# One block of a depthwise convolution summed on VectorE instead of TensorE, with every transpose on TensorE and a later store of the bf16 weights

## The chip, the cores and the metric

The kernel runs on all 8 cores of one Trainium2 chip, two sequences of 2048 tokens per core, with no exchange between cores. The metric is the device time of the slowest core in microseconds. Each core has TensorE (PE, with its weight loads as PEld), VectorE (DVE), ScalarE (ACT), GpSimd (POOL), SyncE (SP, which here only issues DMAs) and 16 DMA engines that serve the queues of all issuers.

## The reference, cut to what matters

```python
h = rms_norm(x, norm_g)                       # x: (16, 2048, 1024)
proj = h @ w_in                               # one combined projection, 9232 columns
(c_val, c_gate, c_z, q, k, v, g_lr, g_r, m_conv, m_gla) = jnp.split(proj, IN_SPLITS, axis=-1)
# branch A: u = c_val * sigmoid(c_gate); causal depthwise convolution of 31 taps, + bias;
#           LayerNorm over the 1024 channels, silu, times silu(c_z), @ w_conv_out
y_conv = conformer_conv_branch(c_val, c_gate, c_z, conv_w, conv_b, ...)
# branch B: gated linear attention in chunks, 4 heads, keys 128 wide, values 256 wide
log_a = log_sigmoid(g_lr @ gate_w2 + gate_b) / 16
o = rms_norm(gla_chunked(q, k, v, log_a), gla_norm_g)
y_gla = (o * silu(g_r)) @ w_gla_out
y = sigmoid(m_conv) * y_conv + sigmoid(m_gla) * y_gla
out = rms_norm(x + y @ w_out, final_g)
```

## The kernel before, in words

A core works through 8 tiles of 512 tokens, called tile 0 to tile 7 here. All weights are cut into 96 units of 128 x 1024 elements, and every tile uses all 96 in one order: GLU gate and value (units 0 to 15, in pairs), values V (16 to 23), convolution (24 to 31), queries and keys (32 to 39), output gate GR (40 to 47), silu gates CZ (48 to 55), merge gates MC (56 to 63), then the two branch outputs and the merge gate of the GLA branch mixed (64 to 87), and the output projection (88 to 95). Activations lie channels on partitions, 512 tokens along the free dimension; one unit is 8 matmuls of 128 x 512, accumulated in one bank of PSUM.

The order of the work is written out by hand, one program for each engine; engines meet at semaphores, and a program never runs ahead of a wait in it.

Weights. In the input they are float32. A "fresh" load (POOL, `fetch`, line 1165) reads 512 KB of float32 and writes 256 KB of bf16 into a slot of `wn` (16 slots, unit g in slot g % 16). In the first `TE` = 3 tiles each unit is stored once as bf16 in DRAM by SP (`store_weights`, line 1349); later tiles load it from there with SP (`load_weights`, line 1325). `stored_in` says in which tile: 0 for units 0 to 31 and the GLA outputs, tile 1 or 2 for the others. A slot is loaded anew when TensorE is done with the unit in it (`unit_done`) and its store has landed. The eight units of the GLA output projection come in tile 0 as float32 through a staging buffer `wf` and are scaled by `gla_norm_g` and cast by DVE and ACT (`casts`). POOL's fetches stand at fixed places of its program: between its last subtraction of the LayerNorm means and the copy of the state for the next chunk (line 1224) there is none.

Convolution. Channels are computed in eight blocks c. DVE writes the GLU result of a block to `u` (line 908); SP shifts it with four DMAs into `u4` (line 1365), so that 32 rows hold 4 shifted copies; TensorE sums the taps with 32 matmuls of 128 x 32 against a diagonal weight (line 421), four at a time side by side. In tile 0 DVE builds these weights (line 885) into slots, and they are stored like the others. ACT reads each block's sum twice (lines 767 and 776: value and square), DVE casts it (line 959), and TensorE sums over channels (`conv_sums`, line 434): pairs 0, 1 and 2 after blocks 2, 4 and 6, pair 3 (blocks 6 and 7) after the first query unit.

Transposes. x is transposed before each tile (32 blocks of 128 x 128, line 366), k four times 4 (line 461), the attention output four times 8 (line 496). TensorE does this for x up to tile 3 and for k and the attention output in tiles 0 to 2; from then on SP issues DMA transposes, and TensorE's stream has none.

## Time and profile before

| | us |
|---|---|
| time before, median of 3 runs (1510.97 to 1512.93) | 1511.94 |
| the profiled execution, its own time | 1507.56 |
| span of its slowest core (core 0) | 1506.0 |
| spans of the 8 cores | 1495.5 to 1506.0 |
| PE busy in the span | 1439.4 |
| DVE / ACT / POOL busy | 695.7 / 618.8 / 458.5 |
| mean granted TensorE clock, core 0 | 0.991 |

The span runs from the first to the last instruction of a core. A busy time is a union of instruction spans, and the end of a matmul is modelled, so for TensorE the distance from one start to the next says what a group costs. A DMA share of 1 means that the packets' times fill all 16 engines; it can be a little above 1.

### The profile page before, as it was taken

To read this page: it belongs to the slowest core of one execution; us is meant where nothing else is said; L and a number is where in the kernel's file an instruction comes from. 1 tells how busy PE (TensorE), PEld (TensorE's weight loads), DVE (VectorE), ACT (ScalarE), POOL (GpSimd) and SP (SyncE) were. 2 spreads that over 40 slices of the span, in tenths; PEclk is the share of its full clock that TensorE was granted. 3 is DMA by queue.
4 is the path that set the end of the run, shared out by engine and by line. 5 is a ranking of instruction groups with operands and counts; after the bars stand their busy time and mean duration, and the time that the engine had idled before them with its cause. 6 is when DMAs were issued, how large, how long until landed. Compare 5 with 4: busy or idle time off the path is not lost.

```text
span 1506.0 us, 27903 instructions; the slowest of 8 cores (1495.5 to 1506.0 us)
## 1 busy us (share of the span) xinstructions
PE 1439.4 (96%) x8720; PEld 677.6 (45%) x8720; DVE 695.7 (46%) x1050; ACT 618.8 (41%) x1089; POOL 458.5 (30%) x649
## 2 busy tenths in 40 slices
PE   3988989999899999999999999999999999999997
PEld 1433534445444454444444454444544444444543
DVE  2535535364253653535535454435535355354533
ACT  2434534455234552445333453325424453334521
POOL 5026441254421544104331232203331043212313
PEclk9998999999999999999999999999999999999999
DMA  9996999969989799895968669595786759686571
GB/s 209 270 228 100 219 226 299 232 117 210 235 272 257 184 236 234 284 298 148 254 187 288 194 179 282 153 317 146 218 246 228 240 157 244 190 295 190 153 225 64
DMA packets 223230, 327.88 MB, mean 218 GB/s; under 512 B 67952, under 2 KB 100848, under 8 KB 223088
## 3 DMA queue, kind: packets, MB, share of 16 engines
q1 hardware_dynamic: 198176, 280.73, 61.1%
q0 software_dynamic: 24912, 45.36, 19.2%
q8 instruction: 76, 1.25, 0.3%
q14 instruction: 66, 0.54, 0.1%
HBM read 281.97 MB, written 41.94 MB: 215 GB/s over the span
## 4 chain that ended last, share of the span: by engine, by line
PE 82%; DMA 7%; issue 3%; POOL 2%; SPq 2%; ACT 1%; DVE 1%; POOLq 0%; DVEq 0%; ACTq 0%
PE ps_pb L352 45%; PE ps_pb L401 13%; PE ps_pb L534 7%; PE ps_pb L421 7%; PE ps_pb L515 6%; DMA sb_wn<-w 4%; DMA w_b<-sb_wn 2%; SPq L1365 1%; DMA sb_U<-x 1%; PE ps_pb L477 1%; PE ps_pb L486 1%; PE ps_pb L474 1%; POOL sb_U L1276 1%; POOL sb_wn L1165 1%; SPq L1349 1%
## 5 line engine op out<-in xcount | busy, mean ns | idle before, releaser
L352 PE MATMUL ps_pb<-sb_hT,sb_wn 128*128 128x512 bf16 x3072 | 693.7, 380 | 8.1 <-DMA sb_wn<-w 6.6
L352 PEld LDWEIGHTS ps_pb<-sb_hT,sb_wn 128*128 128x128 bf16 x3072 | 297.3, 98 | 361.7 <-issue 21.2
L401 PE MATMUL ps_pb<-sb_wn,sb_hT 128*128 128x512 bf16 x1024 | 231.6, 385 | 12.4 <-DMA sb_wn<-w 6.1
L1276 POOL TENSOR_TENSOR sb_U<-sb_U,sb_FP 128x512 f32<-128x512 f32 x64 | 91.9, 1455 | 289.3 <-DVE sb_FP L967 288.8
L401 PEld LDWEIGHTS ps_pb<-sb_wn,sb_hT 128*128 128x128 bf16 x1024 | 100.1, 99 | 137.9 <-issue 23.5
L1165 POOL DMA_DIRECT2D sb_wn<-w x173 | 95.8, 563 | 170.6 <-PE ps_pb L401 68.9
L515 PE MATMUL ps_pb<-sb_big,sb_wn 128*128 128x512 bf16 x512 | 122.6, 383 | 9.7 <-DMA sb_wn<-w 9.7
L1238 POOL TENSOR_TENSOR sb_yb<-sb_FP 128x512 bf16<-128x512 f32 x64 | 81.1, 1269 | 156.2 <-DVE sb_FP L1046 156.2
L1224 POOL TENSOR_SCALAR sb_Rbf<-sb_Tst,sb_gar 128x256 bf16<-128x256 f32 x128 | 75.3, 604 | 162.0 <-DVE sb_Tst L1014 161.9
L352 PE MATMUL ps_pb<-sb_big,sb_wn 128*128 128x512 bf16 x512 | 120.0, 383 | 2.3 <-DVE sb_wn L875 2.1
L421 PE MATMUL ps_pb<-sb_big,sb_wn 128*32 128x512 bf16 x2048 | 116.4, 380 | 0.0
L534 PE MATMUL ps_pb<-sb_wn,sb_yb 128*128 128x512 bf16 x512 | 113.0, 379 | 0.0
L821 ACT ACTIVATE sb_FP<-ps_pb 128x512 f32<-128x512 f32 x64 | 38.0, 594 | 156.5 <-PE ps_pb L352 156.5
L743 ACT ACTIVATE sb_FP<-ps_pb 128x512 f32<-128x512 f32 x64 | 38.1, 597 | 140.8 <-PE ps_pb L352 140.7
L895 DVE SCALAR_TENSOR_TENSOR sb_hb<-sb_xa,sb_ssx,sb_Gn 128x1024 bf16<-128x1024 f32 x30 | 38.5, 1285 | 118.9 <-POOL sb_ssx L1211 115.5
L908 DVE SCALAR_TENSOR_TENSOR sb_u<-sb_FP,ps_pb 128x512 bf16<-128x512 f32 x64 | 43.8, 685 | 102.3 <-PE ps_pb L352 91.8
L976 DVE TENSOR_TENSOR sb_U<-sb_U,sb_FP 128x512 f32<-128x512 f32 x64 | 84.0, 1350 | 10.6 <-POOL sb_U L1276 10.6
L1014 DVE SCALAR_TENSOR_TENSOR sb_Tst<-sb_Tst,sb_gar,ps_pb 128x256 f32<-128x256 f32 x128 | 53.0, 477 | 74.5 <-PE ps_pb L486 74.5
L1046 DVE SCALAR_TENSOR_TENSOR sb_FP<-sb_FP,ps_pb 128x512 f32<-128x512 f32 x64 | 43.9, 686 | 84.3 <-PE ps_pb L352 84.2
L515 PEld LDWEIGHTS ps_pb<-sb_big,sb_wn 128*128 128x128 bf16 x512 | 49.6, 98 | 68.2 <-issue 12.0
L421 PEld LDWEIGHTS ps_pb<-sb_big,sb_wn 128*32 128x32 bf16 x2048 | 56.1, 97 | 52.1 <-issue 5.3
L352 PEld LDWEIGHTS ps_pb<-sb_big,sb_wn 128*128 128x128 bf16 x512 | 50.2, 98 | 64.1 <-issue 4.8
(108 smaller groups left out, 1441.0 us busy)
## 6 DMA issues: line engine op xcount, KB each, us to landing
sb_wn<-w_b SPq DMA_DIRECT2D x579, 256.0 KB, 4.2
sb_wn<-w POOLq DMA_DIRECT2D x173, 256.0 KB, 10.6
sb_big<-sb_u SPq DMA_DIRECT2D x256, 135.0 KB, 3.7
w_b<-sb_wn SPq DMA_DIRECT2D x96, 256.0 KB, 8.1
sb_U<-x SPq DMA_DIRECT2D x34, 512.0 KB, 6.2
out<-sb_U SPq DMA_DIRECT2D x32, 512.0 KB, 7.2
sb_xa<-x SPq DMA_DIRECT2D x30, 512.0 KB, 5.2
sb_wf<-w SPq DMA_DIRECT2D x8, 512.0 KB, 8.1
```

The lines of the kernel that those rows point to most:

```text
L352: i = e.matmul(pb[b][:], lhsT=wap[:, kc * 128:(kc + 1) * 128], rhs=src[:, kc, :], start=(kc == 0), stop=(kc == 7))
L401: i = e.matmul(pb[b][:], lhsT=hT[:, t % 2, kc, s * 128:(s + 1) * 128], rhs=wap[:, (kc % 2) * 512:(kc % 2) * 512 + 512], start=(kc == 0), s ...
L421: i = e.matmul(pb[b][32 * g:32 * g + 32, :], lhsT=wap[:, g * 256 + j * 32:g * 256 + j * 32 + 32], rhs=u4[:, c, g, 4 * j:4 * j + 512], star ...
L515: i = e.matmul(pb[b][:], lhsT=wap[:, kc * 128:(kc + 1) * 128], rhs=aconv[:, kc, :], start=(kc == 0), stop=(kc == 7))
L534: i = e.matmul(pb[b][:], lhsT=yb[:, kc, s * 128:(s + 1) * 128], rhs=wap[:, (kc % 2) * 512:(kc % 2) * 512 + 512], start=(kc == 0), stop=(kc ...
L976: e.tensor_tensor(out=U1[:, c, :], in0=U1[:, c, :], in1=FP[:, RS, :], op=ALU.mult).then_inc(d_lm, 1)
L1014: e.scalar_tensor_tensor(out=Tst[:, h, :], in0=Tst[:, h, :], scalar=gar[:, h, s:s + 1], in1=pb[2 + h // 2][:, (h % 2) * 256:(h % 2) * 256 ...
L1046: e.scalar_tensor_tensor(out=FP[:, c % 4, :], in0=FP[:, c % 4, :], scalar=1.0, in1=pb[b][:], op0=ALU.add, op1=ALU.mult).then_inc(d_wgo, 1)
L1165: e.dma_start(out=slot(g), in_=w_f[g % N_U]).then_inc(s_wq[W.slot[g]], 16)
L1224: e.tensor_scalar(out=Rbf[:, j % 2, h, :], in0=Tst[:, h, :], scalar1=gar[:, h, s:s + 1], scalar2=1.0, op0=ALU.mult, op1=ALU.mult).then_inc ...
L1238: e.tensor_tensor(out=yb[:, c, :], in0=FP[:, 4 + c % 4, :], in1=FP[:, c % 4, :], op=ALU.add).then_inc(g_yb, 1)
L1276: e.tensor_tensor(out=U1[:, c, :], in0=U1[:, c, :], in1=FP[:, MU, :], op=ALU.subtract).then_inc(g_ln, 1)
```

## The change

It does six things.

1. Block 0 of the convolution is now the last 128 channels, kept in plain order, and summed on DVE: 31 taps into two float32 accumulators and one addition (`taps_of`, 32 instructions of 128 x 512 in every tile), dealt out over the GLU, V and convolution stages by `GLU_TAPS`, `VALUE_TAPS`, `CONV_TAPS`. TensorE sums 7 blocks (`N_PE`). In ACT's program the block is c = 7, after block 6, and its two reads now take the accumulator in SBUF. SP shifts 7 blocks instead of 8.
2. All transposes are TensorE's in every tile; SP's DMA transposes go, and ACT empties their PSUM bank in every tile.
3. `gla_norm_g` is applied where ACT empties the transposed attention output (two instructions for one), so staging and casts go; these 8 units are fresh loads of POOL.
4. 22 slots, dealt out over the units that are loaded; look-ahead of POOL 20 instead of 14, of SP 22 instead of 16.
5. Stores over five tiles: tile 0 stores units 32 to 63, tiles 1 to 4 the other loaded units, in the pattern 3, 2, 1, 3, 2, 4, 3 over the unit's number.
6. In tile 0 the convolution's weights are built in `U1` and stored from there, seven stores behind the shifts on SP; ACT's first write to `U1[c]` waits for the stores of blocks 0 to 3, or 4 to 6. POOL gets four more places to fetch at, before the attention.

```diff
-XBAR = 3
-XBAR_X = 4
-NB = 16
-NS = 3
-LEAD = 3
+NB = 22
+N_PE = 7
-TE = 3
+TE = 5
 def stored_in(u):
-    return (1, 2, 2)[LATE.index(u) % 3] if u in LATE else 0
+    return 0 if U_Q(0) <= u < U_WCO(0) else (3, 2, 1, 3, 2, 4, 3)[u % 7]
+GLU_TAPS = (0, 1, 1, 1, 2, 2, 2, 2)
+VALUE_TAPS = (1, 1, 1, 1, 1, 2, 1, 2)
+CONV_TAPS = (2, 2, 2, 2, 2, 1, 0, 0)
...
 # ScalarE
             def o_evict(t, s):
-                if t >= XBAR:
-                    return
                 q.wait_ge(p_ot, nth(t, 4, s))
-                e.activation(out=agla[:, :, s * 128:(s + 1) * 128], in_=pb6[:].rearrange("p (c t) -> p c t", c=8),
-                             func=AF.Copy).then_inc(a_ot, 1)
+                ov = pb6[:].rearrange("p (h k t) -> p h k t", h=4, k=2)
+                av = agla[:, :, s * 128:(s + 1) * 128].rearrange("p (h k) t -> p h k t", k=2)
+                for k in range(2):
+                    i = e.activation(out=av[:, :, k, :], in_=ov[:, :, k, :], func=AF.Copy, scale=pp[:, 24 + k:25 + k])
+                i.then_inc(a_ot, 1)
...
-                    q.wait_ge(p_cm, nth(t, 8, c))
+                    if c < N_PE:
+                        q.wait_ge(p_cm, nth(t, N_PE, c))
+                        summed = pb[conv_bank(c)][:]
+                    else:
+                        q.wait_ge(d_tp, nth(t, 32, 31))
+                        summed = acc[:, 0, :]
                     if t > 0:
                         q.wait_ge(s_out[c // 2], 16 * t)
+                    else:
+                        q.wait_ge(s_cs[c // 4], 16 * (4, N_PE - 4)[c // 4])
...
 # VectorE
+            def taps_of(t, first, count):
+                for k in range(first, first + count):
...
+                    if k < 2:
+                        e.tensor_scalar(out=acc[:, k, :], in0=u[:, 0, k:k + 512], scalar1=tapd[:, k:k + 1],
+                                        scalar2=1.0, op0=ALU.mult, op1=ALU.mult).then_inc(d_tp, 1)
+                    elif k < KTAPS:
+                        q.wait_ge(d_tp, nth(t, 32, k - 2))
+                        e.scalar_tensor_tensor(out=acc[:, k % 2, :], in0=u[:, 0, k:k + 512],
+                                               scalar=tapd[:, k:k + 1], in1=acc[:, k % 2, :],
+                                               op0=ALU.mult, op1=ALU.add).then_inc(d_tp, 1)
+                    else:
+                        q.wait_ge(d_tp, nth(t, 32, 30))
+                        e.tensor_tensor(out=acc[:, 0, :], in0=acc[:, 0, :], in1=acc[:, 1, :],
+                                        op=ALU.add).then_inc(d_tp, 1)
...
 # GpSimd
-            fetch(0, 0)
+            fetch(0, 0, NB)
...
+                for i in range(0, 8, 2):
+                    fetch(t, U_GR(0) + i)
                 for s in range(4):
                     if s < 3:
                         state_bf16(t, s + 1)
...
 # SyncE
+            def store_conv(c):
+                q.wait_ge(d_bc, c + 1)
+                e.dma_start(out=w_b[U_CONV(c)], in_=conv_rows(c)).then_inc(s_cs[c // 4], 16)
...
                 load_weights(t, U_V(0))
-                shift(t, 7)
-                for uid in range(U_V(0), U_CZ(0)):
+                shift(t, N_PE - 1)
+                for uid in range(U_V(0), U_CONV(0)):
                     load_weights(t, uid)
-                    if uid == U_GR(0):
-                        k_transpose(t)
+                if t == 0:
+                    for c in range(N_PE):
+                        store_conv(c)
+                for uid in range(U_CONV(0), U_CZ(0)):
+                    load_weights(t, uid)
```

## Rows read from the trace of the kernel before

**Rows 1.** The page: busy us and share of the span of the engines.
```profile
PE 1439.4 (96%) x8720; PEld 677.6 (45%) x8720; DVE 695.7 (46%) x1050; ACT 618.8 (41%) x1089; POOL 458.5 (30%) x649
```

**Rows 2.** Busy time by tile: stretch, us, engines' busy, clock, DMA share, GB/s.
```profile
28.00:241.60 213.60, 193.37 (x1149) 88.56 (x1150) 98.75 (x141) 91.81 (x154) 76.31 (x119) 0.96 0.97 212
241.60:432.92 191.32, 183.21 (x1138) 87.04 (x1136) 87.41 (x130) 82.02 (x143) 73.91 (x114) 0.99 0.92 216
432.92:617.37 184.45, 180.84 (x1137) 86.89 (x1136) 85.62 (x130) 81.80 (x143) 63.34 (x95) 1.00 0.89 236
...
1145.04:1320.91 175.87, 175.87 (x1057) 82.53 (x1056) 82.97 (x130) 72.42 (x131) 44.89 (x58) 1.00 0.75 220
1320.91:1506.00 185.09, 174.36 (x1044) 81.89 (x1042) 83.55 (x130) 63.59 (x119) 45.49 (x53) 0.98 0.60 187
```

**Rows 3.** TensorE in order of time, tile 2: transposes between units.
```profile
524.16 0.39 PE L461 MATMUL ps_pb<-sb_identb,sb_ks 128*128 128x128 bf16 x4
524.39 5.34 PE L352 MATMUL ps_pb<-sb_hT,sb_wn 128*128 128x512 bf16 x24
...
534.78 0.61 PE L496 MATMUL ps_pb<-sb_identb,sb_big 128*128 128x128 bf16 x8
535.22 3.62 PE L352 MATMUL ps_pb<-sb_hT,sb_wn 128*128 128x512 bf16 x16
```

**Rows 4.** TensorE in order of time, tile 5: end of the convolution.
```profile
1023.48 1.91 PE L421 MATMUL ps_pb<-sb_big,sb_wn 128*32 128x512 bf16 x32
1025.32 1.90 PE L352 MATMUL ps_pb<-sb_hT,sb_wn 128*128 128x512 bf16 x8
1027.15 0.40 PE L434 MATMUL ps_pb<-sb_sgr,sb_onesb 128*32 128x512 bf16 x4
```

**Rows 5.** ScalarE in order of time, tile 5: the last block's two reads.
```profile
1025.50 0.69 ACT L767 ACTIVATE sb_U<-ps_pb,sb_pp 128x512 f32<-128x512 f32 x1 [0.68 <-PE ps_pb L421]
1026.08 0.68 ACT L776 ACTIVATE sb_sgr<-ps_pb,sb_pp 128x512 bf16<-128x512 f32 x1
```

**Rows 6.** Groups by line on VectorE: count, busy us, mean ns, idle before.
```profile
L976 DVE TENSOR_TENSOR sb_U<-sb_U,sb_FP 128x512 f32<-128x512 f32 x64 | 84.0, 1350 | 10.6 <-POOL sb_U L1276 10.6
...
L1059 DVE SCALAR_TENSOR_TENSOR sb_U<-sb_U,sb_ssx,sb_Gf 128x1024 f32<-128x1024 f32 x32 | 40.9, 1282 | 12.7 <-POOL sb_ssx L1247 12.4 <-issue 0.3
```

**Rows 7.** Tile 0 by stage (first query at 91.25), columns as in rows 2.
```profile
28.04:77.60 49.56, 46.66 (x228) 20.07 (x232) 24.96 (x33) 17.17 (x21) 5.61 (x11) 1.00 1.07 258
77.60:91.25 13.65, 13.65 (x252) 6.74 (x243) 3.67 (x8) 8.85 (x14) 2.31 (x6) 1.00 1.01 220
91.25:130.00 38.75, 26.96 (x111) 9.95 (x108) 23.06 (x21) 11.60 (x16) 22.43 (x30) 0.88 1.07 198
130.00:150.00 20.00, 20.00 (x104) 9.90 (x103) 5.93 (x13) 10.02 (x23) 6.89 (x13) 0.88 0.27 37
```

**Rows 8.** DMA queues on the page: packets, MB, share of 16 engines.
```profile
q1 hardware_dynamic: 198176, 280.73, 61.1%
q0 software_dynamic: 24912, 45.36, 19.2%
```

**Rows 9.** The shift DMAs of line 1365, issued in 30 to 60 us.
```profile
L1365 SPq DMA_DIRECT2D sb_big<-sb_u x14: 541/670/3517, 34.7 to 57.0; - x14
...
DMA to landing us min/median/max: 8.6/14.8/20.0
```

**Rows 10.** The same line, issued in 70 to 78 us.
```profile
L1365 SPq DMA_DIRECT2D sb_big<-sb_u x9: 542/605/943, 69.5 to 76.8; - x9
...
DMA to landing us min/median/max: 3.1/4.5/5.9
```

**Rows 11.** The bf16 stores of line 1349, issued in 77 to 95 us.
```profile
L1349 SPq DMA_DIRECT2D w_b<-sb_wn x14: 319/354/970, 77.6 to 93.8; - x14
...
DMA to landing us min/median/max: 7.0/13.7/17.2
```

**Rows 12.** TensorE in order of time, tile 0: start of the convolution.
```profile
76.41 5.37 PE L421 MATMUL ps_pb<-sb_big,sb_wn 128*32 128x512 bf16 x96
```

More of the change, by code:

```diff
@@ L88, in __init__, with at @@
             last[sl] = g
-            if self.fresh[g] and is_gla(g % N_U):
-                k = len(staged)
-                self.stage[g], self.stage_use[g] = k % NS, k // NS + 1
-                self.engine[g] = "A" if k % 2 else "D"
-                casts[self.engine[g]] += 1
-                self.cast[g] = casts[self.engine[g]]
-                staged.append(g)
-            elif not self.built[g]:
-                way = (sl, self.fresh[g])
-                landed[way] = landed.get(way, 0) + 1
-                self.land[g] = landed[way]
+            way = (sl, self.fresh[g])
+            self.land[g] = landed[way] = landed.get(way, 0) + 1
             if self.keep[g]:
                 stored[sl] = self.store_no[g] = len(self.store_no)
-        self.staged = staged
-        self.stored_at = {g % N_U: g for g in range(n) if self.keep[g]}
+        self.stored_at = {g % N_U: g for g in self.seq if self.keep[g]}
+    def at(self, t, uid):
+        g = t * N_U + uid
+        return g if g < 0 else len([x for x in self.seq[:g] if x < g])
 class Queue:
@@ L618, in scalar_program @@
             next_bank = turn.next
-            turn_cast = {"next": 0}
-            def casts(t, uid):
-                while turn_cast["next"] < len(W.staged) and W.staged[turn_cast["next"]] <= t * N_U + uid + LEAD:
-                    g = W.staged[turn_cast["next"]]
-                    turn_cast["next"] += 1
-                    if W.engine[g] != "A":
-                        continue
-                    if W.prev[g] is not None:
-                        q.wait_ge(*unit_done(W.prev[g] // N_U, W.prev[g] % N_U))
-                    if W.stores_before[g] is not None:
-                        q.wait_ge(*store_done(W.stores_before[g]))
-                    q.wait_ge(s_wf[W.stage[g]], 16 * W.stage_use[g])
-                    q.wait_ge(c_pp, 16)
-                    for k in range(2):
-                        i = e.activation(out=by_half(slot(g), k), in_=by_half(wf[:, W.stage[g], :], k), func=AF.Copy,
-                                         scale=pp[:, 24 + k:25 + k])
-                    i.then_inc(a_wc, 1)
             def x_squares(t, s):
@@ L1154, in fetch @@
             def fetch(t, uid, lead=NB - 2):
-                while fetched[0] < EARLY and fetched[0] < t * N_U + uid + lead:
-                    g = fetched[0]
+                while fetched[0] < W.early and fetched[0] < W.at(t, uid) + lead:
+                    g = W.seq[fetched[0]]
                     fetched[0] += 1
-                    if not W.fresh[g] or g in W.stage:
+                    if not W.fresh[g]:
                         continue
```

241 lines of the change are left out of this document (69 added, 172 removed).

## The prediction

> **What bounds the kernel now.** I read the page first, then the busy times cut at the start of each tile, then TensorE's timeline inside a tile of each sort, and last the DMAs of tile 0. The page says that TensorE is busy for 1439.4 of 1506.0 us [rows 1]; no other engine passes 46%. Cut by tile [rows 2], the reader is to see two regimes. From tile 3 on TensorE has no idle time at all: a tile is 175.87 us long and 175.87 us busy, at full clock, with the DMA engines at 0.75. There only TensorE's own instructions count, and each one added or removed moves the time one for one. Tiles 0, 1 and 2 take 213.6, 191.3 and 184.5 us with a DMA share of 0.97, 0.92 and 0.89. They carry the same units plus the transposes that later tiles give to DMA, and they wait for weights. So the change is worth two sums of opposite sign: what it does to TensorE's stream in eight tiles, and how much of the early waiting it removes.
>
> **TensorE's stream.** A group of 4 transposes takes 524.39 - 524.16 = 0.23 us of the stream, one of 8 takes 535.22 - 534.78 = 0.44 us [rows 3]. A tile has 4 groups of 4 for k, 4 of 8 for the attention output and 4 of 8 for the next x: 0.9 + 1.8 + 1.8 = 4.5 us. Check: tile 2 has them, and 175.87 + 4.5 = 180.4 leaves 4.1 us of its 184.45 for waits [rows 2]. The change adds 4.5 us to each of tiles 3 to 6 and 2.7 us to tile 7, which has no next x. One block of the convolution is 32 matmuls, 1025.32 - 1023.48 = 1.84 us with the switch to the next shape, about 1.76 without it [rows 4]; I take 1.76 off every tile.
>
> **A wait that the change adds in every tile.** Before, the last block leaves TensorE at 1025.3, ACT reads it at 1025.50 and 1026.08 [rows 5], and the channel sums of pair 3 start at 1027.15, with one query unit between [rows 4]; the square is ready at 1026.76, 0.4 us early. In the new program ACT reads block 6 when TensorE leaves the convolution, and block 7, which TensorE never computed, still comes behind it: four reads 0.58 us apart instead of two. Counted from the convolution's end, the last starts at 0.18 + 3 x 0.58 = 1.92 and ends at 2.6 us; with 0.1 us for reading SBUF and the semaphore the sums can start at 2.7 instead of 1.83. That stops TensorE for 0.9 us (0.5 to 1.3), and the query units queued behind the wait stop with it. Everything after it (mean, variance, the scaling on DVE and POOL) moves by the same amount and holds nothing new.
>
> A tile of the late sort is then 175.87 + 4.5 - 1.76 + 0.9 = 179.5 us: +3.6 in each of tiles 3 to 6, +1.8 in tile 7, together +16.3 us.
>
> **VectorE.** The 32 new instructions are 128 x 512 with float32 in SBUF. The nearest row has 1024 elements in 1282 ns [rows 6], so 0.6 to 0.65 us each, 20 us a tile. DVE is busy 83 of 176 us [rows 2], and the taps stand where it is idle: 11 in the GLU stage (27.6 us long), 10 in V (13.8 us, six evictions of 0.7), 11 in the convolution, at most 2 x 0.6 + 0.43 in 1.8 us per block. The last sum is finished at block 5, ahead of ACT's turn. I cost this at nothing; below zero it can't go, as DVE does nothing less in the late tiles. The dear end is the other row: 1350 ns for a tensor_tensor that runs beside POOL's [rows 6]. POOL's arithmetic stands after the means, behind the last tap, so I take the first row. In tile 0 DVE also builds 7 weights (1.2 us each) in the V stage, 18 us of work in 14; 4 us late there, behind the wait below. ACT's second eviction instruction (0.6 for 0.6, with one more start) and its evictions in tiles 3 to 7 stand where they stand in tile 2, which shows no wait for them.
>
> **The DMAs of tile 0.** Prices: 19.2% of 1506 us over 173 fresh loads is 1.67 us each; 61.1% over 280.7 MB is 3.3 us per MB, so 0.86 for a plain load or store, 0.45 for a shift, 1.72 for 512 KB of x [rows 8]. Tile 0 before: 80 fresh, 8 staged, 40 stores, 32 shifts, 12 loads of x or residual, 5 us of constants and 16 plain loads for tile 1 make 236 us; at a share of 1.04 while busy, plus 15 us in which the engines idle at 130 to 150 (share 0.27, [rows 7]), that is 243, and tile 1 starts at 241.6. The budget holds. That idle stretch is POOL's: it has no place to fetch between its last subtraction and the state. The new places and slots fill it, in tile 1 too. After: 88 fresh, 39 stores, 28 shifts, the same x and constants: 147 + 34 + 13 + 21 + 5 = 219 us, or 211 at 1.04, and no such hole.
>
> What speaks against it is the order. Shifts issued while POOL's queue is full land 14.8 us later, up to 20.0 [rows 9]; those issued when POOL stood at waits for stores land after 4.5 us [rows 10]; stores in a crowd take 7.0 to 17.2 [rows 11]. After the change POOL issues 22 fresh loads at once, then one per finished unit, with no store to wait for: 45 by 75 us. SP's 28 shifts and, behind them, 7 stores of convolution weights share the engines with them all the way. By rows 8 the work issued until 77 us is 45 x 1.67 + 28 x 0.45 + 7 x 0.86 + 12 for x and constants = 106 us, so the last of it lands near 104. ACT may not write `U1[0]` before stores 0 to 3 are down: at best 70 + 13.7 = 84 us, at worst 104. I take 100, near the worst: they stand last but three on a queue beside a full one, and a queue beside a full one is what rows 9 show. The Trainium skill, "DMA: Bandwidth & Descriptors", section "Queues, rings and completion order", says that each engine "round-robins between the queue rows it has work for, at *packet* granularity"; all these transfers have 128 rows, so each of SP's would pass together with one fresh load. By that rule alone store 3 would be down at 34.7 + 28 x (0.45 + 1.67) + 4 x (0.86 + 1.67) = 104 us and tile 1 would start at 241; by the landings of rows 11 alone it is 84, and 229. The 14.8 us of rows 9 against the 4.5 of rows 10 speak for the rule.
>
> TensorE enters the convolution at 76.4 [rows 12]; it can run blocks 0 to 3 and then has no bank: it stands from about 83 to 101.5. The first query comes at 107 instead of 91.3 [rows 7]. From there a tile needs 119.7 us without transposes (from 1025.32 to the next tile at 1145.0, [rows 2, 4]), so 125 with them and the 0.9: 232. The clock fell to 0.88 after the waits of before, 7 us of lost speed in 59 us [rows 7]; a pause of 18 us should do the like, and I add 5. Tile 1 then starts at 237 instead of 241.6: -4.6 us, bounds -15 (stores at 84, then DMA-bound at about 229) and +5.
>
> **Tiles 1 to 3.** Floor 179.5. Before, the first 24 units of tile 1 were plain loads (21 us); now they are fresh: 40 + 13 for shifts + 7 for the outputs + 3 for stores = 63 us of DMA beside 41 us of TensorE. The longer look-ahead covers most, I leave 4.5 us of waits (0 to 12): 184.0, or -7.3. Tile 2: fresh loads 48 (37 before), stores 16 (37 before), 2.5 us of waits instead of 4.1 (0 to 6): 182.0, -2.4. Tile 3 has 32 fresh loads and 24 stores where it had none: 132 us of DMA at share 0.75, + 26 + 21 - 15 for the transposes = 164 of 180, 1 us of waits.
>
> **Sum** in the profiled execution's terms: -4.6 - 7.3 - 2.4 + 1.0 + 16.3 = +3.0 us, 1509.0 us of span and 1510.6 with the 1.6 around it. The median of the runs is 4.4 above this execution, so 1511.94 + 3.0 = 1514.9.
>
> **Rivals.** (a) *The stores are not starved.* They land as in rows 11, TensorE waits 1 to 3 us, and the filled hole pays: tile 0 is DMA-bound at 229, 8 us better than forecast, tile 1 gives 0 to 3 of it back: 1507, down to 1500. For it: SP's transfers are small. Against: rows 9. Chance 0.27. (b) *ACT's extra pair costs nothing*, because ACT gets ahead or TensorE's next unit covers it: 8 x 0.9 = 7.2 less, 1507.7. Against: rows 4 and 5 show only 0.4 us of slack. Chance 0.11. (c) *The queue stays crowded*: in tiles 1 to 3 POOL now fetches in the GLU stage, shifts lag 15 to 20 us, and blocks 4 to 6 of the convolution wait 3 to 5 us in each, with tile 0 at its worst: +14, so 1529. Decides where a shift's lag passes the 14 us of the V stage plus the blocks ahead of it. Chance 0.17. (d) *The taps run at 1350 ns*: 31 x 0.7 = 22 us more per tile, the sum is late by some 5 us in each: +40, 1555. Against: POOL idle there. Chance 0.07.
>
> **How the numbers follow.** The forecast has 0.38, between 1508 and 1521. 0.2% (3 us) is about what a measurement of this kernel can tell from no change. Faster: (a) 0.22, (b) 0.08, forecast 0.02, together 0.32. Same: 0.05 + 0.03 + 0.16 = 0.24. Slower: forecast 0.20, (c) 0.17, (d) 0.07, together 0.44. The range 1499 to 1530 takes in (a) to (c) and leaves out (d) and the tails, 0.15 to 0.2.
>
> **What would show it.** Late tiles of 179.5 us, all busy but for one gap of 0.9 us, ahead of the pair-3 sums and released by ACT's square of the last block; 1792 convolution matmuls instead of 2048; no wait of TensorE for a tap. In tile 0, a gap before block 4 of the convolution, behind ACT's read of block 0 waiting for a store; no DMA share under 0.5 at 130 to 150; a start of tile 1 near 237. I am wrong in sign if tile 1 starts before 232, or if the gap ahead of the sums is missing.

## The result and the profile after

The changed kernel takes 1524.89 us (median of 4 runs, 1523.78 to 1525.83), the kernel before 1512.43 (4 runs, 1510.97 to 1513.00): a ratio of 1.0084, with a 95% interval of 1.0066 to 1.0101. It is slower by 12.5 us. Runs in which the cores of one die showed a lower granted clock and a longer span are left out of all medians and ratios here. The profiled execution took 1525.83 us, with a span of 1523.6 on its slowest core (core 4); the other cores lie between 1509.3 and 1522.2. The forecast for that execution was 1510.6, so the profile has 15.2 us to account for; the median of the runs was missed by 10.0, because the profiled execution of before lay 4.4 under its median and this one lies 0.9 above.

The page, lines that answer to [rows 1] and [rows 8]:

```profile
PE 1435.8 (94%) x8689; PEld 692.7 (45%) x8832; DVE 842.4 (55%) x1297; ACT 666.2 (44%) x1169; POOL 492.1 (32%) x704
...
q1 hardware_dynamic: 136224, 245.64, 50.1%
q0 software_dynamic: 32832, 59.78, 25.0%
```

The span is 17.6 us longer. By this page TensorE is busy for 3.6 us less than before and idle for 87.8 us instead of 66.6, but the page lists 8689 matmuls for 8832 weight loads: 143 matmul records are missing on this core, and their time counts as idle. On core 3, where none is missing, TensorE is busy for 1444.4 of 1522.2 us, 5.0 more than before, and idle for 77.8. Cut by tile (stretch, length, busy us of PE, PEld, DVE, ACT and POOL, granted clock, DMA share, GB/s), as in [rows 2]:

```profile
27.58:240.50 212.92, 185.50 (x1099) 87.48 (x1118) 109.82 (x164) 87.02 (x150) 87.79 (x147) 0.95 0.98 200
240.50:428.78 188.28, 180.90 (x1088) 86.87 (x1105) 103.53 (x162) 83.36 (x147) 74.14 (x112) 0.98 0.87 198
428.78:615.20 186.42, 179.40 (x1086) 86.39 (x1103) 103.38 (x162) 82.85 (x147) 68.60 (x101) 0.99 0.88 217
615.20:800.20 185.00, 178.53 (x1089) 86.15 (x1106) 103.76 (x162) 83.40 (x147) 58.57 (x83) 1.00 0.82 226
800.20:979.58 179.38, 177.60 (x1087) 86.29 (x1104) 103.60 (x162) 83.09 (x147) 47.91 (x63) 1.00 0.70 214
...
1338.31:1523.60 185.29, 174.53 (x1044) 83.92 (x1059) 103.97 (x162) 70.33 (x131) 45.71 (x53) 0.99 0.51 165
```

Against [rows 2] tile 0 is 0.7 us shorter and tile 1 3.0, tile 2 is 2.0 us longer, tile 3 9.1 (it was a late tile of 175.9), tiles 4 to 6 3.5 each and tile 7 0.2: 18.1 us, less 0.4 for the earlier start. Core 0, from which [rows 2] come, had the longest tile 0 of its execution: 213.4 us in TensorE's timeline, against 201.8 to 209.9 on the other seven cores. The medians of the eight cores, before and after, are 206.1 and 210.7 us for tile 0, 190.8 and 185.7 for tile 1, 185.3 and 186.6 for tile 2, 176.2 and 182.9 for tile 3. So core against core tile 0 did not shrink but grew by 4.6 us, and the 0.7 us above are the difference between two slowest cores.

Tiles 4 to 6 are alike and 179.4 us long, 0.1 off the forecast. The miss is ahead of them. Against the forecast, tile 1 starts 3.5 us late (240.5 instead of 237), and tiles 1, 2 and 3 take 188.3, 186.4 and 185.0 us instead of 184.0, 182.0 and 180.5: 4.3 + 4.4 + 4.5 = 13.2 us. Tile 7 gives back 1.6 of it, the late tiles 0.3: 14.8, and the span is 14.6 over the forecast 1509.0. (In tile 7 TensorE's part grew from 174.4 to 176.3 us, as forecast; the tail behind its last matmul shrank from 10.7 to 9.0 us, for a reason that is not shown.) Tiles 1 to 3 take 8.9, 7.0 and 5.6 us more than the floor of 179.4, 21.5 in sum, where 8 were forecast. Of these, 13.8 are waits for shifts and 1.4 for fresh weights; a granted clock of 0.98 and 0.99 in tiles 1 and 2 is, by an estimate from these rows, worth 5 to 6. Which waits those are, the view of TensorE's waits over the whole span names (what it waited for; us, count, longest):

```profile
PE ps_pb L406 <- DVE sb_sgr L893: 20.4, 2, 20.2
...
PE ps_pb L393 <- DMA sb_big<-sb_u: 13.8, 7, 4.2
PE ps_pb L338 <- ACT sb_hT L596: 8.0, 3, 5.5
PE ps_pb L406 <- ACT sb_sgr L720: 5.2, 8, 0.8
PE ps_pb L373 <- DVE sb_vT L881: 2.8, 4, 1.4
```

The first is one stall in tile 0. The second is the convolution (L393) waiting seven times for a shift DMA, all in tiles 1 to 3. The fourth is the forecast gap ahead of the pair-3 sums, once in each of eight tiles.

The stall of tile 0, in TensorE's order of time; it answers to [rows 12]:

```profile
77.85 5.36 PE L393 MATMUL ps_pb<-sb_big,sb_U 128*32 128x512 bf16 x96
...
103.36 0.62 PE L406 MATMUL ps_pb<-sb_sgr,sb_onesb 128*32 128x512 bf16 x4 [20.15 <-DVE sb_sgr L893]
103.74 5.97 PE L393 MATMUL ps_pb<-sb_big,sb_U 128*32 128x512 bf16 x64
```

After three blocks it stands for 20 us at the sums of pair 0, which need DVE's cast of what ACT reads. ACT's first read of a block:

```profile
100.16 0.69 ACT L711 ACTIVATE sb_U<-ps_pb,sb_pp 128x512 f32<-128x512 f32 x1 [21.55 <-DMA w_b<-sb_U]
```

It waited 21.55 us for the stores of the convolution's weights and ran at 100.16; the forecast had 100. The busy times by stage show the idle stretch (5.36 busy of 25.51) and what it did to the granted clock afterwards, 0.90; the stretch 130 to 150 is the one whose DMA share was 0.27 in [rows 7]. The fourth line cuts the time anew, and the fifth is POOL's fetches on the page:

```profile
77.85:103.36 25.51, 5.36 (x97) 2.50 (x97) 9.61 (x15) 3.80 (x7) 1.59 (x3) 0.70 1.09 287
103.36:130.00 26.64, 25.75 (x213) 11.70 (x216) 18.92 (x29) 12.71 (x18) 9.24 (x12) 0.90 0.68 183
130.00:150.00 20.00, 18.04 (x95) 8.90 (x95) 11.31 (x11) 11.16 (x23) 10.80 (x15) 1.00 1.02 215
...
110.00:130.00 20.00, 19.11 (x141) 8.70 (x136) 14.48 (x22) 10.94 (x15) 9.24 (x12) 1.00 0.59 133
...
L1085 POOL DMA_DIRECT2D sb_wn<-w x228 | 126.3, 568 | 99.8 <-DVE sb_FP L901 40.5
```

So while the hole of 130 to 150 is gone, there is another ahead of it: the share is 0.59 at 110 to 130. The stall holds up everything behind the channel sums, DVE's means (L901) too; POOL's program stands at its wait for them for 40.5 us, up to 120.6, and fetches nothing meanwhile (25.2 us in the first experiment below, which has no stall).

And the landings: the shifts of tile 0 issued in 60 to 80 us, then the seven stores of convolution weights behind them, then the shifts of tile 2 (count: shortest, median and longest time of an issue, and when; below it the time to the landing). They answer to [rows 9 to 11]:

```profile
L1281 SPq DMA_DIRECT2D sb_big<-sb_u x10: 604/1440/4034, 59.4 to 75.5; - x10
...
DMA to landing us min/median/max: 19.2/20.4/22.7
...
L1265 SPq DMA_DIRECT2D w_b<-sb_U x7: 407/1380/3859, 79.2 to 89.8; - x7
...
DMA to landing us min/median/max: 11.3/15.0/16.0
...
L1281 SPq DMA_DIRECT2D sb_big<-sb_u x28: 530/604/2967, 447.9 to 482.6; - x28
...
DMA to landing us min/median/max: 2.3/3.5/12.5
```

In tile 0 the queue is as crowded as forecast. In tile 2 it is not: a shift lands 3.5 us after its issue. It is *issued* late. SP's own waits in 428 to 490 us:

```profile
SPq L103 <- DMA w_b<-sb_wn: 16.0, 4, 8.4
SPq L103 <- DVE sb_U L993: 8.3, 3, 5.5
```

SP stands for 16.0 us at weight loads whose slot is still being stored, and for 8.3 at the output stores of the tile before. In the kernel before the same stretch of SP (432 to 490) shows no wait for a weight store, 1.7 us for the output stores and 12.7 for slots that TensorE's convolution still used. Its program is in order, so the shifts behind these stand too. SP's timeline, start of tile 2 (428.78) and the last shifts, with TensorE's wait for one of them (a second view, in the fence below it):

```profile
437.86 9.86 SPq L1249 DMA_DIRECT2D sb_wn<-w_b  x2
447.92 3.46 SPq L1281 DMA_DIRECT2D sb_big<-sb_u  x4
...
480.72 2.50 SPq L1281 DMA_DIRECT2D sb_big<-sb_u  x4
```

```profile
486.75 3.06 PE L393 MATMUL ps_pb<-sb_big,sb_wn 128*32 128x512 bf16 x32 [3.02 <-DMA sb_big<-sb_u]
```

The first shifts leave 19.1 us into the tile, the last four 51.9. In the kernel before, whose tile 2 starts at 432.92 [rows 2], the same view has:

```profile
440.71 3.62 SPq L1365 DMA_DIRECT2D sb_big<-sb_u  x4
...
468.61 3.14 SPq L1365 DMA_DIRECT2D sb_big<-sb_u  x4
```

That is 7.8 and 35.7 us into the tile, with a block more to shift.

**Two theories** come out of this. Theory 1: the stall of tile 0 is the buffer that the convolution's weights share with ACT's output, and the crowded queues are only how it is paid. Theory 2: the waits of tiles 1 to 3 are SP's look-ahead of 22: it puts loads, whose slot is not yet free, ahead of the shifts. The rivals are that POOL's full queue does both, that the taps on DVE do it, or that the new choice of stores and fetches costs more than it brings.

### The profile page after: what moved, and what is told of

Same layout as the page of the kernel before. It is cut to its first block, busy times and chain, and to the rows that moved or that the text cites. A ratio compares the mean times of both kernels' runs of the same rounds, so it can differ in the third digit from the quotient of the medians.

```text
span 1523.6 us, 28459 instructions; the slowest of 8 cores (1509.3 to 1523.6 us)
## 1 busy us (share of the span) xinstructions
PE 1435.8 (94%) x8689; PEld 692.7 (45%) x8832; DVE 842.4 (55%) x1297; ACT 666.2 (44%) x1169; POOL 492.1 (32%) x704
## 4 chain that ended last, share of the span: by engine, by line
PE 79%; SPq 8%; DMA 7%; issue 2%; ACT 2%; DVE 1%; POOL 1%; POOLq 0%; ACTq 0%; DVEq 0%
PE ps_pb L324 44%; PE ps_pb L373 10%; PE ps_pb L480 7%; PE ps_pb L499 6%; SPq L1281 5%; PE ps_pb L393 4%; DMA w_b<-sb_wn 4%; SPq L1249 1%; PE ps_pb L338 1%; DMA w_b<-sb_U 1%; PE ps_pb L461 1%; DMA sb_U<-x 1%; PE ps_pb L444 1%; PE ps_pb L447 1%; PE ps_pb L453 1%
## 5 line engine op out<-in xcount | busy, mean ns | idle before, releaser
L373 PE MATMUL ps_pb<-sb_wn,sb_hT 128*128 128x512 bf16 x1001 | 224.7, 379 | 7.3 <-DVE sb_vT L881 2.8
L836 DVE SCALAR_TENSOR_TENSOR sb_big<-sb_u,sb_tapd,sb_big 128x512 f32<-128x512 bf16 x232 | 164.0, 744 | 0.0
L1085 POOL DMA_DIRECT2D sb_wn<-w x228 | 126.3, 568 | 99.8 <-DVE sb_FP L901 40.5
L480 PE MATMUL ps_pb<-sb_big,sb_wn 128*128 128x512 bf16 x488 | 118.5, 379 | 1.3
L324 PE MATMUL ps_pb<-sb_big,sb_wn 128*128 128x512 bf16 x504 | 117.9, 379 | 0.4
L393 PE MATMUL ps_pb<-sb_big,sb_wn 128*32 128x512 bf16 x1568 | 93.2, 392 | 13.8 <-DMA sb_big<-sb_u 13.8
L958 DVE SCALAR_TENSOR_TENSOR sb_big<-ps_pb,sb_sso,sb_sgr 128x256 bf16<-128x256 f32 x128 | 53.1, 477 | 53.8 <-POOL sb_sso L1153 52.0
L986 DVE SCALAR_TENSOR_TENSOR sb_U<-ps_pb,sb_U 128x512 f32<-128x512 f32 x64 | 43.4, 689 | 70.1 <-PE ps_pb L499 70.1
L499 PEld LDWEIGHTS ps_pb<-sb_wn,sb_yb 128*128 128x128 bf16 x512 | 49.4, 98 | 62.5 <-issue 4.9
L324 PEld LDWEIGHTS ps_pb<-sb_big,sb_wn 128*128 128x128 bf16 x512 | 50.1, 98 | 60.4
```

What stands on the lines that cost most here:

```text
L324: i = e.matmul(pb[b][:], lhsT=wap[:, kc * 128:(kc + 1) * 128], rhs=src[:, kc, :], start=(kc == 0), stop=(kc == 7))
L373: i = e.matmul(pb[b][:], lhsT=hT[:, t % 2, kc, s * 128:(s + 1) * 128], rhs=wap[:, (kc % 2) * 512:(kc % 2) * 512 + 512], start=(kc == 0), s ...
L393: i = e.matmul(pb[b][32 * g:32 * g + 32, :], lhsT=wap[:, g * 256 + j * 32:g * 256 + j * 32 + 32], rhs=u4[:, c, g, 4 * j:4 * j + 512], star ...
L480: i = e.matmul(pb[b][:], lhsT=wap[:, kc * 128:(kc + 1) * 128], rhs=aconv[:, kc, :], start=(kc == 0), stop=(kc == 7))
L499: i = e.matmul(pb[b][:], lhsT=yb[:, kc, s * 128:(s + 1) * 128], rhs=wap[:, (kc % 2) * 512:(kc % 2) * 512 + 512], start=(kc == 0), stop=(kc ...
L836: e.scalar_tensor_tensor(out=acc[:, k % 2, :], in0=u[:, 0, k:k + 512], scalar=tapd[:, k:k + 1], in1=acc[:, k % 2, :], op0=ALU.mult, op1=AL ...
```

## The experiments

Each is the changed kernel with the edit shown, unless another base is named, and what was expected was written before each run. They ran on three chips, each beside runs of the kernel before. Chip A, 1513.76 us for the kernel before (19 runs): the convolution's rows, the POOL queue, SP's look-ahead, and the first transposes by DMA. Chip B, 1513.06 (7): both edits together, POOL's places, the block put back, the sums later. Chip C, 1517.45 (18): the old stores, the cut taps, and the last two kernels. On chip C cores 4 to 7 had a granted clock of about 0.985 and cores 0 to 3 of about 0.995, so its kernels are compared by ratios, and their tiles are read on cores 0 to 3. Elsewhere a tile is that of the slowest core, unless a median of the eight cores is named.

**Other rows for the convolution's weights of tile 0** (theory 1).

```diff
         def conv_rows(c):
-            return U1[:, c, :].bitcast(BF16)
+            return (hT[:, 1, 2 * c:2 * c + 2, :] if c < 4 else yb[:, 2 * c - 8:2 * c - 6, :]).rearrange("p a t -> p (a t)")
...
-                    else:
-                        q.wait_ge(s_cs[c // 4], 16 * (4, N_PE - 4)[c // 4])
```

> The changed kernel (1524.9 us), with the convolution's weights of tile 0 built in the second half of hT (blocks 0 to 3) and in yb (4 to 6) instead of U1, so that ScalarE's first reads of the convolution no longer wait for their stores; the stores stay where they are on SyncE's queue. Theory 1 (the gate: TensorE stands 20.2 us in tile 0 because ScalarE waits for four stores that land at 100 us): the wait of the first channel sums goes from 20.2 to under 4 us; what is late next are the shifts of blocks 4 to 6, which land 20 us after issue, 5 to 10 us of waits; tile 0 is 8 to 12 us shorter, 1514 to 1518 us. Rival (tile 0 is bound by the sum of its transfers, whatever the order): the wait turns up in front of later weights and tile 0 stays at 210 to 213 us, 1523 to 1526 us.

1515.5 us, ratio 1.0012 (1.0000 to 1.0025), 9.4 us under the changed kernel. The waits for the stores stand instead where those rows are written next. TensorE's waits for DVE's cast (the longest is the last number), and the window of tile 0:

```profile
PE ps_pb L406 <- DVE sb_sgr L895: 4.4, 2, 4.2
```

```profile
27.70:225.40 197.70, 185.12 (x1116) 86.84 (x1117) 109.57 (x164) 86.89 (x150) 88.22 (x147) 0.99 1.07 215
```

The stall of 20.2 us is down to 4.2, and tile 0 is 15.2 us shorter (13.3 by the medians of the cores), at a DMA share of 1.07; at 110 to 130 the share is 1.06 instead of 0.59. Theory 1 holds. Tile 2 took 191.6 us instead of 186.4: a part of the gain is given back where theory 2 has its place (2.5 us over tiles 1 to 3 by the medians).

**A shorter POOL queue in tile 0** (the rival: the queue's depth).

```diff
-            fetch(0, 0, NB)
+            fetch(0, 0, 14)
...
-                    fetch(t, U_CV(c))
-                fetch(t, U_Q(0) + 1)
+                    fetch(t, U_CV(c), 14 if t == 0 else NB - 2)
+                fetch(t, U_Q(0) + 1, 14 if t == 0 else NB - 2)
```

> The changed kernel, with GpSimd's look-ahead in tile 0 at 14 units instead of 20 to 22 until the queries; nothing else. Theory 1b (SyncE's transfers are late because GpSimd's queue is always full): the shifts issued at 60 to 76 us land in under 12 us instead of 20.4, the conv-weight stores in under 10 instead of 15, and the first channel sums wait 8 to 14 us instead of 20.2; some of it comes back as waits for weights from 90 us on, so 1517 to 1524 us. Rival (the shifts' lag comes from the engines' total load, not from the other queue's depth): landing times within 2 us of the changed kernel's, the wait at 20 us and the time at 1525 to 1530.

1524.9 us, ratio 1.0080 (1.0059 to 1.0100): the same as without the edit. Landings of the same two groups as above, shifts and then stores:

```profile
L1281 SPq DMA_DIRECT2D sb_big<-sb_u x10: 589/1500/3785, 59.7 to 75.2; - x10
...
DMA to landing us min/median/max: 11.7/18.2/20.3
...
L1265 SPq DMA_DIRECT2D w_b<-sb_U x7: 392/572/1554, 78.7 to 84.8; - x7
...
DMA to landing us min/median/max: 6.7/7.9/8.4
```

The stores land after 7.9 us instead of 15.0, the stall is 11.4 us instead of 20.2, and tile 0 is 4 us shorter, which tiles 1 to 3 (190.1, 190.9, 183.0) of the slowest core give back; by the medians tile 0 is 2.6 shorter and the three 0.8 longer. The shifts, issued while POOL's queue was working in both kernels, lag nearly as before. The stores found it run dry: its share of the 16 engines is 65% in 76 to 84 us and 0.1% in 84 to 93. So here the depth of POOL's queue counted only where it emptied. The Trainium skill, "DMA: Bandwidth & Descriptors", section "Queues, rings and completion order", says that an engine takes turns between the queues that have work, a packet at a time. The trace agrees in that a shallower queue of POOL's left the lag of the shifts near 20 us (18.2). The time that the prediction works out by that rule for the last needed store, 104 us, stands against 100.16; its sum of all transfers gives 104 as well, so the rule is not singled out by it.

**A shorter look-ahead of SP** (theory 2). In the GLU stage of tiles 1 to 7, 16 units as before the change, not 22.

```diff
-            def load_weights(t, uid):
+            def load_weights(t, uid, lead=NB):
...
-                while loaded[0] < W.n and loaded[0] < at + NB:
+                while loaded[0] < W.n and loaded[0] < at + lead:
...
-                    load_weights(t, U_CV(c))
+                    load_weights(t, U_CV(c), NB if t == 0 else NB - 6)
```

> The changed kernel, with SyncE's look-ahead in the GLU stage of tiles 1 to 7 at 16 units instead of 22, so that fewer plain loads, each behind the landing of the store of its slot's last unit, stand ahead of the shifts in its program. Theory 2 (TensorE's 13.8 us of waits for shifts in tiles 1 to 3 come from SyncE standing at store waits before it issues them): the last shift of tile 2 is issued by 475 us instead of 483, the waits for shifts fall from 13.8 to under 4 us, the time to 1514 to 1518. Rival (the shifts land late because they share the engines with fresh loads): issue times earlier, landing times longer than the 3 us of now, waits 10 us or more, 1522 to 1526 us.

1513.52 us, ratio 1.0004 (0.9992 to 1.0016), 11.4 us under the changed kernel. TensorE's waits for shifts, then SP's timeline in tile 2:

```profile
PE ps_pb L393 <- DMA sb_big<-sb_u: 2.3, 2, 1.5
```

```profile
431.50 3.18 SPq L1281 DMA_DIRECT2D sb_big<-sb_u  x4
...
470.06 2.72 SPq L1281 DMA_DIRECT2D sb_big<-sb_u  x4
```

The waits for shifts fall from 13.8 to 2.3 us, tiles 1 to 3 are 179.6, 182.7 and 180.5 us, 542.8 in sum instead of 559.7, and tile 0 keeps its length (213.8) and its stall. By the medians of the cores the three take 540.3 us instead of 556.5. The shifts of tile 2 now land later after their issue, 6.0 us in the median instead of 3.5, but they leave earlier by more; SP's waits for weight stores in that tile fall from 16.0 to 6.0 us. Theory 2 holds: the 16.9 us are more than the 13.2 that the forecast missed in these tiles. That it is loads behind stores is shown for tile 2. In tile 1 of the changed kernel SP stands at them for 3.5 us only, and for 13.2 at the output stores, so for that tile the runs show that the length of the look-ahead decides, not by which wait.

**Both edits together**, the rows of the first and the look-ahead of the third:

```diff
-            return U1[:, c, :].bitcast(BF16)
+            return (hT[:, 1, 2 * c:2 * c + 2, :] if c < 4 else yb[:, 2 * c - 8:2 * c - 6, :]).rearrange("p a t -> p (a t)")
...
-                    load_weights(t, U_CV(c))
+                    load_weights(t, U_CV(c), NB if t == 0 else NB - 6)
```

> The changes of the runs e1 and e4 together: convolution weights of tile 0 outside U1 without ScalarE's wait for their stores, and SyncE's look-ahead of 16 in the GLU stage of tiles 1 to 7. Theories 1 and 2 name separate places (tile 0; tiles 1 to 3), so the gains of 9.4 and 11.4 us add: tile 0 near 198 us, tiles 1 to 3 at 179.5 to 183, 1502 to 1506 us, faster than the kernel before. Rival (both gains draw on the same transfers, what is taken from one is late in the other): 1510 us or more, with waits for weights in tile 1.

1501.24 us, ratio 0.9917 (0.9897 to 0.9936): faster than the kernel before by 0.8% and than the changed kernel by 1.7%. The two edits alone are worth 0.72% and 0.80%, so they about add up: by the median spans of the cores they are worth 11.9 and 16.8 us alone and 24.6 together. Its windows of tiles 0 and 1 (184.2 us instead of 188.3):

```profile
28.30:224.80 196.50, 184.29 (x1098) 87.19 (x1117) 109.53 (x164) 87.01 (x150) 88.07 (x146) 0.99 1.07 215
224.80:409.00 184.20, 178.22 (x1088) 85.90 (x1105) 103.59 (x162) 83.39 (x147) 74.14 (x112) 1.00 0.92 202
```

**What single parts are worth.** The new choice of stores, undone in this kernel of both edits:

```diff
-TE = 5
+TE = 3
...
-    return 0 if U_Q(0) <= u < U_WCO(0) else (3, 2, 1, 3, 2, 4, 3)[u % 7]
+    late = [x for x in range(U_Q(0), N_U) if not (64 <= x < 88 and G_ORDER[x - 64][0] == "go")]
+    return (1, 2, 2)[late.index(u) % 3] if u in late else 0
```

> Run e7 with the kernel before's choice of tiles for the stores (GLU, V and the GLA outputs in tile 0, the others in tiles 1 and 2), so 24 stores of 0.86 us of DMA stand in the GLU and V stages of tile 0 and the weights of those stages are plain loads from tile 1 on. Theory 7 (tiles 1 to 3 lose their time to fresh loads and stores around the GLU stage, tile 0 gains it): tile 0 is 6 to 12 us longer than e7's 197, with waits for shifts before the convolution's last blocks; tiles 1 and 3 are at 179.5 to 181 instead of 184 to 185; the sum within 4 us of e7, 1499 to 1505 us. Rival (the new choice is what makes tile 0 short): 1508 us or more. Rival (it never mattered once the conv weights were out of the way): tile 0 at 197 to 200 and 1493 to 1497 us.

1528.51 us, ratio 1.0060 (1.0035 to 1.0084), against 0.9917 with the new stores. The expected sum missed, and the first rival came: the new choice is what makes tile 0 short. Tile 0 is 211.2 us instead of 196.5, 14.7 more. TensorE waits in it for shifts (8.6 us, the longest 7.4) and for fresh loads (5.3), where the kernel of both edits shows 0.8 and none, and POOL stands for 52.9 us at slots whose store is not down. Tile 3 is at 179.5 us, as expected; tile 1 is at 183.4.

The four new places for POOL to fetch, undone in the first experiment's kernel:

```diff
-                for i in range(0, 8, 2):
-                    fetch(t, U_GR(0) + i)
```

> The kernel of run e1, without the four new places at which GpSimd fetches between its last subtraction and the attention. Theory 5 (those places fill the hole that the kernel before had at 130 to 150 us): the DMA share of that stretch falls from about 1 to under 0.6 again in tile 0, and tile 0 is 5 to 12 us longer than e1's 197.7. Rival (22 slots alone cover the stretch, as loads issued earlier last through it): tile 0 within 2 us of 197.7.

Two runs, 1514.12 and 1540.9 us, too few and too far apart for a total, so only the profile (of the first) is read. The window that had a share of 0.27 in [rows 7]:

```profile
130.00:150.00 20.00, 20.00 (x130) 11.47 (x129) 10.26 (x22) 12.02 (x33) 13.12 (x23) 1.00 0.97 227
```

The share is 0.97 and tile 0 takes 196.7 us, 1.0 less than with the places. The places show no gain there. With the old stores and the new places the share of this stretch is 0.86, so the choice of stores does not bring back the hole either. What is left are the 22 slots and the longer look-ahead behind them, which no run undid for this stretch.

The block of the convolution that left TensorE, put back as 32 matmuls of the same shape (the taps on DVE stay):

```diff
+                q.wait_ge(a_cs, nth(t, 8, 3))
+                for j in range(8):
+                    for g in range(4):
+                        e.matmul(pb[0][32 * g:32 * g + 32, :], lhsT=onesb[:, 0:32], rhs=scanm[:],
+                                 start=(j == 0), stop=(j == 7), tile_position=(0, 32 * g))
```

> The changed kernel, with 32 more matmuls of 128 x 32 by 512 on TensorE in every tile, where the eighth block of the convolution stood before (after the sums of pair 2); they write a free bank that nobody reads, from constants, so the output stays. It prices what VectorE's block saves. Theory 4 (the block is worth its 1.76 us less the gap that it opens ahead of the pair-3 sums): late tiles grow from 179.4 to 180.4 us and the gap released by ScalarE's square goes from 0.7 us to under 0.1. Rival (the block is worth its full length, the gap has another cause): 181.1 us and the gap stays.

One run, 1529.28 us. A late tile:

```profile
980.10:1160.40 180.30, 179.25 (x1120) 87.09 (x1137) 103.79 (x162) 83.11 (x147) 45.04 (x58) 1.00 0.62 196
```

0.9 us more than 179.4, not 1.76: the matmuls cover the gap ahead of the sums, and TensorE shows no wait for ACT there. So the block on DVE is worth 0.9 us in a tile.

The sums of pair 3 behind the second query, the means behind the third:

```diff
-                    if h == 0:
-                        conv_sums(t, 3)
...
+                        conv_sums(t, 3)
+                    if h == 2:
```

> The changed kernel, with the sums of pair 3 after the second query unit instead of the first and the means after the third, on TensorE and VectorE alike. Theory 4: the gap of 0.7 us ahead of the sums goes, late tiles are 178.7 us instead of 179.4, 5 us in all, 1519 to 1521 us. Rival (the chain behind the sums is tight as well: mean, variance, eight subtractions and scalings, silu, then ScalarE's reads of the output gate): the gap turns up as a wait of the output gate's matmuls for ScalarE, late tiles 179.4 or more, 1524 to 1530 us.

1526.83 us, ratio 1.0091 (1.0075 to 1.0108). A late tile is now all busy, 0.9 us shorter:

```profile
978.80:1157.30 178.50, 178.50 (x1105) 86.16 (x1104) 104.55 (x162) 82.92 (x147) 45.30 (x58) 1.00 0.62 198
```

The late tiles show the gain, some 3 us over tiles 4 to 7, the total does not, against the expectation of 1519 to 1521. Tiles 0 to 3 took 771.7 us instead of 772.6 (769.3 instead of 768.8 by the medians), so the early tiles gain nothing, and the spread of the runs (1522.86 to 1527.41) covers the rest.

The taps cut to 4 elements each, which leaves most of that block's convolution out:

```diff
-                        e.scalar_tensor_tensor(out=acc[:, k % 2, :], in0=u[:, 0, k:k + 512],
-                                               scalar=tapd[:, k:k + 1], in1=acc[:, k % 2, :],
+                        e.scalar_tensor_tensor(out=acc[:, k % 2, 0:4], in0=u[:, 0, k:k + 4],
+                                               scalar=tapd[:, k:k + 1], in1=acc[:, k % 2, 0:4],
```

> The changed kernel, with 29 of the 31 taps of VectorE's block cut to 4 of 512 elements, so that block 0 of the convolution is not computed; instructions, waits and order stay. Theory 6 (VectorE has room for the taps outside tile 0): late tiles stay at 179.4 us, the gap of 0.7 us ahead of the sums too; in tile 0 the 2.8 us for which TensorE waits for VectorE's casts of V shrink to under 1.5. The 20 us behind the stores stay. Rival (the taps' length holds up ScalarE's turn at the last block): late tiles at 178.7 or less.

Two runs, 1539.54 and 1549.11 us, more than with whole taps; the mean granted clocks of its cores were 0.974 to 0.987, so no total is read. A late tile, on core 3, and one of TensorE's waits there:

```profile
973.40:1152.80 179.40, 178.64 (x1105) 86.27 (x1104) 88.67 (x162) 83.13 (x147) 44.87 (x58) 1.00 0.63 197
```

```profile
PE ps_pb L373 <- DVE sb_vT L881: 0.4, 1, 0.4
```

DVE is busy for 15 us less and the tile is as long as before: outside tile 0 the taps cost nothing. In tile 0 the waits of the V stage for DVE go from 2.8 to 0.4 us. The stall stays (24.3 us on this core, its sums now waiting for ACT), and so do 9.4 us of waits for shifts (9.2 on the same core of the changed kernel): the taps cause neither.

**Transposes back to DMA.** k from tile 3 and x from tile 4 on the changed kernel, one DMA transpose for the 16 of k on TensorE and four for the 32 of x:

```diff
+                e.dma_start_transpose(out=kts.rearrange("p h s t -> p (h s) t"),
+                                      in_=ks[:].rearrange("p h t -> p (h t)")).then_inc(s_kt[0], 16)
...
+                e.dma_start_transpose(out=hT[:, t % 2, :, s * 128:(s + 1) * 128], in_=hb[:, s % 2, :]).then_inc(s_xt[s][0], 16)
```

> The changed kernel, with the transposes of k from tile 3 on and of x from tile 4 on given back to DMA; those of the attention output stay on TensorE. Theory 3 (late tiles are TensorE's stream alone): tiles 4 to 6 shrink from 179.4 to 176.7 us, tile 3 by 2.7 and tile 7 by 0.9, 11.6 us in all, so 1513 to 1514 us. Rival (the DMA transposes delay shifts and weights, which had a part in the 175.87 us of before): tiles 4 to 6 at 178 or more, 1519 us or more.

1531.59 us, ratio 1.0106 (1.0080 to 1.0132). The window of tile 3, a late tile, and what tile 3 waits for:

```profile
619.30:816.10 196.80, 178.43 (x1057) 83.62 (x1056) 103.37 (x162) 76.83 (x139) 58.19 (x83) 0.97 0.89 228
993.10:1169.80 176.70, 175.97 (x1057) 83.59 (x1056) 103.36 (x162) 76.95 (x139) 44.91 (x58) 1.00 0.69 209
```

```profile
PE ps_pb L359 <- DMA sb_hT<-sb_hb: 13.0, 1, 13.0
```

A late tile gains the 2.7 us that the transposes cost. Tile 3 loses 12: the transposes for tile 4 stand on SP behind loads whose stores, now spread to tile 4, are not down (19.3 us of such waits in 740 to 820, beside 9.2 for DVE's `hb` and 14.5 for DVE's and TensorE's other work). It looks like theory 2 in another place; the next run, with no such loads ahead of the transposes, bears that out.

So they go behind the last store: k in tiles 5 to 7, x for tiles 6 and 7, on the kernel of 1501.24.

```diff
+XBAR = 5
+XBAR_X = 6
...
+                if t >= XBAR:
+                    return
```

> Run e7 (1501.2 us) with the transposes of k by DMA in tiles 5 to 7 and of x in tiles 6 and 7, where no weight is stored any more. Theory 3 with the cause that run e3 showed (there the x transposes for tile 4 stood in SyncE's program behind loads that waited for stores, and TensorE waited 13.0 us for one): late tiles fall by 0.9 us for k and 1.8 for the next x, 6.2 us in all, no wait for a transpose, 1494 to 1497 us. Rival (DMA transposes in the late tiles cost TensorE waits by themselves): a wait for sb_hT or for k shows, 1499 us or more.

1507.85 us on chip C, ratio 0.9938 (0.9919 to 0.9958). Tiles 5 and 6 are 176.7 us with no wait for a transpose and tile 7 0.9 shorter, the 6 us that were expected, but the total is not under the ratio of 0.9917. By the medians of the cores tile 0 takes 200.6 us there instead of 196.8 and tiles 1 to 3 551.5 instead of 546.5; whether the chip or the edit does that is open. With the sums and means moved as well:

```diff
-                    if h == 0:
-                        sums_rest(t)
...
+                    if h == 2:
```

> Run e9 with the sums of pair 3 after the second query unit and the means after the third. In run e6 the gap of 0.75 us went in every late tile (178.6 us), but the time of the changed kernel did not fall by the 5 us that this makes. Theory 4: with the waits of tiles 1 to 3 mostly gone the 8 x 0.75 us show, 5 to 6 us under e9, 1489 to 1492 us. Rival (the first tiles give it back, as the chain behind the sums starts 1.7 us later there): within 2 us of e9.

1504.26 us, ratio 0.9909 (0.9883 to 0.9934). A middle and a late tile on core 0:

```profile
411.70:590.30 178.60, 178.60 (x1106) 86.10 (x1105) 104.27 (x162) 82.97 (x147) 68.76 (x101) 1.00 0.92 227
...
1123.50:1299.80 176.30, 176.09 (x1058) 83.39 (x1057) 104.52 (x162) 76.92 (x139) 45.42 (x58) 1.00 0.71 209
```

Both beat the kernel before. Whether this one beats 0.9917 stays open, since the intervals overlap and they ran on two chips. On cores 0 to 3 its tiles 1 to 7 together are the shortest measured; its tile 0 is not (a median of 200.0 us against 197.2 with both edits).

## Why the prediction was right in sign and short in size

The measured 1524.89 us lies in the stated range of 1499 to 1530, but not in the 1508 to 1521 that the prediction gave its own forecast; it is nearer to rival (c), 1529, than to the 1514.9 of the sum.

**Right: TensorE's stream.** Late tiles of 179.4 us for 179.5. The gap ahead of the pair-3 sums is there in each tile, 0.73 for 0.9 us, released by ACT as said:

```profile
1036.85 0.40 PE L406 MATMUL ps_pb<-sb_sgr,sb_onesb 128*32 128x512 bf16 x4 [0.73 <-ACT sb_sgr L720]
```

With transposes at 4.5 us and the block at 1.76, what a late tile loses is settled; putting the block back (+0.9) and moving the sums (-0.9) confirm the two smaller terms. TensorE's part of tile 7 grew by 1.9 us for the 1.8 forecast; that its tail would shrink by 1.7 was not foreseen. That ACT's pair might be free (rival b) is out.

**Right: DVE.** The page has the group of the taps:

```profile
L836 DVE SCALAR_TENSOR_TENSOR sb_big<-sb_u,sb_tapd,sb_big 128x512 f32<-128x512 bf16 x232 | 164.0, 744 | 0.0
```

That is 20.5 us a tile for 29 of the 32 instructions; the other three take 1.6, so 22.1 us where 20 were forecast (DVE's busy time rose by 20.6, as its subtractions got shorter). They are slower than the 0.6 to 0.65 us of the forecast, but didn't run at 1350 ns (rival d), and cutting the taps changed no late tile, so the cost of nothing was right.

**Right in mechanism and nearly in time, wrong in place: tile 0.** ACT's first read came at 100.16, and taking the shared rows away took the stall away, so rival (a), stores that are not starved, is out. The place was wrong: TensorE does not run on to block 4, since the sums of pair 0 already stand after block 2 in its program and need ACT. The stall thus began a block sooner; 20.15 us for 18. Tile 1 started 3.5 us later than forecast. The term of -4.6 us for tile 0 was wrong beyond that: it takes core 0 for the kernel, whose tile 0 was the longest of eight, and by the medians the tile grew by 4.6. The gain was to come from the filled hole, and the stall opened another one at 110 to 130.

**Wrong: the reason why the hole of 130 to 150 us fills.** The new places don't do it: without them the share is 0.97. By exclusion it is the slots and their look-ahead. The share of 1.02 came for one of the two causes given.

**Failed in size: the waits left in tiles 1 to 3.** The prediction put 4.5, 2.5 and 1.0 us there, from a budget of DMA time beside TensorE's time, and called the longer look-ahead a cover. It measured 8.9, 7.0 and 5.6. The budget was not the limit: the DMA share of tiles 1 and 2 fell from 0.92 and 0.89 to 0.87 and 0.88, and that of tile 3 is 0.82. Rival (c) had the right victim, the shifts, and nearly the right price (+14), but the wrong cause: a crowded queue with a lag of 15 to 20 us, where tile 2 has 3.5. What failed is that the step of the look-ahead was read for what it loads early and not for what it puts in SP's program ahead of the shifts. Each of its loads needs a free slot, and with stores in five tiles many a slot waits for its store. With 16 instead of 22 units 11.5 of the 13.8 us of waits for shifts are gone, and 16.9 us of the three tiles.

## What to carry to other kernels

On an engine that issues in order, a longer look-ahead moves waits forward as well as loads: before it is lengthened, list what stands behind each new wait on that queue, and look at when the short, urgent transfers are issued, not only at how fast they land. A budget of DMA time gives the floor of a stage but says nothing of this; the view of the issuer's own waits does. When a budget is checked against one core, look at the others too: the tile 0 that it matched here was the longest of eight. And a buffer that doubles as the source of stores gates its next writer by the slowest queue of the kernel, so give it rows whose next writer comes late.
